# One decode-and-prefill layer on 8 cores: the sample tokens' state update moved from the mixer's slots to the feed-forward tiles

### What does this kernel compute?

```python
# hybrid_layer, for prompts (T = 2048, h0 = 0) and for sample tokens (T = 1, h0 = state_ssm)
hn = rmsnorm(x, norm1_w); z, xbc, dt_raw, v = split(hn @ w_in)
xbc = silu(causal_dwconv(xbc))                  # width 4; xs, bm, cm = split(xbc)
y_ssd, h_new = ssd_scan(xs, dt, a, bm, cm, h0)  # for T = 1: h_new = exp(dt*a)*h0 + (dt*x) B;  y = C . h_new
x = x + concat([rmsnorm(y_ssd * silu(z)), y_pool]) @ w_out
u = causal_dwconv(rmsnorm(x, norm2_w) @ w_up)   # width 3, 5632 channels
gate, val = split(u)
x = x + (silu(gate) * val) @ w_down             # then the final rmsnorm
```

### Which lines change?

The two instructions that form the new state leave the mixer's slots, and so does the store of it. The slots load a state, multiply by C and sum. The spread rows of dtx, the decay and B move to buffers that live on. In feed-forward tiles 1, 2 and 3, in pairs 2 to 17, a step loads the old state again into a buffer of its own (`Hf`), GpSimd forms dtx times B in a second one (`Tf`), VectorE forms the new state behind the pair's last tap, and it is stored.

```diff
                 e.tensor_reduce(y_r[:, s, rows], Pb, AX.X, ALU.add).then_inc(*h_dve.did(i, "y"))
-                wait(e, h_pool, i, "xb")
-                e.scalar_tensor_tensor(Hs[i % 2], Hs[i % 2], dec_r[:, s:s + 1], Tb,
-                                       ALU.mult, ALU.add).then_inc(*h_dve.did(i, "h"))
 
...
                 e.tensor_tensor(Pb, Hs[i % 2], bc(C_r[:].unsqueeze(1), [128, PC, NST]), ALU.mult).then_inc(*h_pool.did(i, "hc"))
-                wait(e, h_dve, i - 1, "h")
-                e.tensor_tensor(Tb, bc(dtx_r[:, s, rows].unsqueeze(2), [128, PC, NST]), bc(B_r[:].unsqueeze(1), [128, PC, NST]),
-                                ALU.mult).then_inc(*h_pool.did(i, "xb"))
 
...
             if i >= 2:
-                e.wait_ge(*h_st[i % 2].after(i - 2))
+                e.wait_ge(*h_pool.after(i - 2, "hc"))
             e.dma_start(out=Hs4[:, i % 2, :], in_=ssm_in[:, s, rows.start * NST:rows.stop * NST]).then_inc(*h_ld[i % 2].did(i))
 
-        def state_store(e, i):
-            s, rows = step_rows(i)
-            e.wait_ge(*h_dve.after(i, "h"))
-            e.dma_start(out=ssm_out[:, s, rows.start * NST:rows.stop * NST], in_=Hs4[:, i % 2, :]).then_inc(*h_st[i % 2].did(i))
-
         def sample_back(e, src, i, what):
 
-            e.wait_ge(*h_st[i].after(NIT - 2 + i))
+            e.wait_ge(*h_pool.after(NIT - 2 + i, "hc"))
             if what == "z":
...
     xb = sb(fst, "xb", [128, 2, D])
+    Hf = sb(fst, "Hf", [128, 2, PC * NST])
+    Tf = sb(fst, "Tf", [128, 2, PC * NST])
     xr = WA[:, up_at:up_at + 4 * D].bitcast(F32).rearrange("p (a b) -> p a b", a=2)
...
         return A[:, 3 * half + fc % 3, :]
+
+    UPDATES = {(t, fc): 16 * (t - 1) + fc - 2 for t in range(1, NT2) for fc in range(2, 18)}
+
+    def rows4(v):
+        return v.rearrange("p (a n) -> p a n", a=PC)
 
...
             e.activation(sq, sq, AF.Exp, scale=-0.5).then_inc(*dn_act.did(t, j, "rstd"))
+
+        def update_load(e, i):
+            s, rows = step_rows(i)
+            if i >= 2:
+                e.wait_ge(*h_st[i % 2].after(i - 2))
+            e.dma_start(out=Hf[:, i % 2, :], in_=ssm_in[:, s, rows.start * NST:rows.stop * NST]).then_inc(*g_ld[i % 2].did(i))
+
+        def update_store(e, i):
+            s, rows = step_rows(i)
+            e.wait_ge(*g_dve.after(i))
+            e.dma_start(out=ssm_out[:, s, rows.start * NST:rows.stop * NST], in_=Hf[:, i % 2, :]).then_inc(*h_st[i % 2].did(i))
+
+        def update_rows(e, t):
+            for i in range(16 * (t - 1), 16 * t):
+                update_store(e, i)
+                if i + 2 < NIT:
+                    update_load(e, i + 2)
+
+        def update_term(e, i):
+            s, rows = step_rows(i)
+            if i >= 2:
+                e.wait_ge(*g_dve.after(i - 2))
+            e.tensor_tensor(rows4(Tf[:, i % 2, :]), bc(dtx_r[:, s, rows].unsqueeze(2), [128, PC, NST]),
+                            bc(B_r[:].unsqueeze(1), [128, PC, NST]), ALU.mult).then_inc(*g_pool.did(i))
+
+        def update_state(e, i):
+            s, _ = step_rows(i)
+            e.wait_ge(*g_ld[i % 2].after(i))
+            e.wait_ge(*g_pool.after(i))
+            e.scalar_tensor_tensor(Hf[:, i % 2, :], Hf[:, i % 2, :], dec_r[:, s:s + 1], Tf[:, i % 2, :],
+                                   ALU.mult, ALU.add).then_inc(*g_dve.did(i))
 
...
                                     in_=st_ffn.rearrange("b k (q c p) -> c (b k) q p", c=4, p=128)[c]).then_inc(*stf_ld.did(c))
+                    update_rows(e, t)
                 load_residual(e, t, 0)
                 load_residual(e, t, 1)
+                if t == 0:
+                    update_load(e, 0)
+                    update_load(e, 1)
+                elif t < LAST:
+                    update_rows(e, t)
                 for j in range(4):
...
                         e.tensor_copy(halo2[:, cc, :], Rt(half, fc)[:, T2:T2 + 2]).then_inc(*up_pool.did(t, fc, half, "save"))
+                    if (t, fc) in UPDATES:
+                        update_term(e, UPDATES[t, fc])
 
...
                     tap(e, t, fc, 1, 1)
+                    if (t, fc) in UPDATES:
+                        update_state(e, UPDATES[t, fc])
                 gate_mult(e, t, 20)
...
```

More of the change, by code:

```diff
@@ L134, in build_pass @@
     eps_t = sb(st, "eps_t", [128, 1])
+    dtx_r = sb(st, "dtx_r", [128, 3, P])
+    dec_r = sb(st, "dec_r", [128, 3])
+    B_r = sb(st, "B_r", [128, NST])
     n1w = vecA[:, 0:8]
@@ L178, in build_pass @@
     h_pool = signal("h_pool")
+    g_ld = [signal(f"g_ld{i}", 16) for i in range(2)]
+    g_pool = signal("g_pool")
+    g_dve = signal("g_dve")
     h_dve = signal("h_dve")
@@ L295, in build_pass @@
     Hs = [Hs4[:, i, :].rearrange("p (a n) -> p a n", a=4) for i in range(2)]
-    Tb = Hs4[:, 2, :].rearrange("p (a n) -> p a n", a=4)
     Pb = Hs4[:, 3, :].rearrange("p (a n) -> p a n", a=4)
-    dtx_r = sb(ws, "dtx_r", [128, 3, P])
     y_r = sb(ws, "y_r", [128, 3, P])
-    dec_r = sb(ws, "dec_r", [128, 3])
-    B_r = sb(ws, "B_r", [128, NST])
     C_r = sb(ws, "C_r", [128, NST])
@@ L2090, in _ @@
                         rows_out(e, c - 2)
-                    state_store(e, i)
                     state_load(e, i + 2)
```

### What did one profiled run look like?

One profiled execution on the slowest core, in us unless ns is written; L12 is line 12 of the kernel. 1 busy time (PEld: TensorE's weight loads), 2 busy tenths in 40 slices (PEclk: granted clock), 3 DMA queues, 4 the chain that ended last, 5 costly groups with the idle time before them and its releaser, 6 DMA issues. The chain is left out here.

```text
span 1235.1 us, 30334 instructions; the slowest of 8 cores (1228.5 to 1235.1 us)
## 1 busy us (share of the span) xinstructions
PE 1087.5 (88%) x8103; PEld 646.4 (52%) x8103; DVE 886.0 (72%) x1719; ACT 843.1 (68%) x1864; POOL 414.9 (34%) x907
## 2 busy tenths in 40 slices
PE   3278879888999989998897889999999999989996
PEld 2156556566666666666664434444445444545542
DVE  2237788888887888888886449936993699369852
ACT  3178778787877777778786258846884688467731
POOL 4111434344333343443253048503640364023300
PEclk9979999999999999999999899999999999999998
DMA  9671192212212121122169869624002300221012
GB/s 163 121 101 35 40 175 80 84 60 91 74 49 83 53 96 69 53 79 75 57 128 176 160 150 160 98 69 137 1 1 85 120 1 2 86 78 35 2 46 86
DMA packets 55690, 100.66 MB, mean 82 GB/s; under 512 B 8065, under 2 KB 35641, under 8 KB 55412
## 3 DMA queue, kind: packets, MB, share of 16 engines
q0 software_dynamic: 20640, 30.07, 17.0%
q1 hardware_dynamic: 34166, 65.64, 16.4%
q10 hardware_dynamic: 718, 3.02, 0.9%
HBM read 104.09 MB, written 25.76 MB: 105 GB/s over the span
## 5 line engine op out<-in xcount | busy, mean ns | idle before, releaser
L2481 PE MATMUL ps<-hnA,WA 128*128 128x512 bf16 x1408 | 311.0, 381 | 6.3 <-DVE hnA L2246 4.0
L2239 DVE SCALAR_TENSOR_TENSOR A<-R,vecB,A 128x512 f32<-128x512 f32 x352 | 243.6, 747 | 35.4 <-ACT A L2385 28.1
L2481 PEld LDWEIGHTS ps<-hnA,WA 128*128 128x128 bf16 x1408 | 136.5, 98 | 170.0 <-issue 11.4
L1464 DVE SCALAR_TENSOR_TENSOR Acc<-Rst,vecA,Acc 128x256 f32<-128x256 f32 x384 | 171.7, 510 | 56.5 <-ACT Acc L1051 45.2
L490 PE MATMUL ps<-hnA,WA 128*128 128x256 bf16 x1280 | 173.7, 284 | 11.8 <-ACT Acc L1051 10.1
L2368 POOL COPY halo<-R 128x2 f32<-128x2 f32 x176 | 84.5, 480 | 281.0 <-ACT R L2384 274.9
L2294 PE MATMUL ps<-w_dn_sb,actT 128*128 128x512 bf16 x704 | 155.4, 379 | 1.8 <-DVE actT L2230 1.8
L490 PEld LDWEIGHTS ps<-hnA,WA 128*128 128x128 bf16 x1280 | 125.5, 101 | 40.7 <-issue 18.0
L2384 ACT ACTIVATE R<-ps 128x512 f32<-128x512 f32 x176 | 105.2, 598 | 54.5 <-PE ps L2481 41.6
L2385 ACT ACTIVATE A<-ps,vecB 128x512 f32<-128x512 f32 x176 | 136.1, 774 | 0.0
L1835 POOL COPY Rst<-halo 128x3 f32<-128x3 f32 x128 | 30.9, 243 | 292.7 <-DVE Acc L1464 277.2
(11 more groups left out here) (263 smaller groups left out, 1914.0 us busy)
## 6 DMA issues: line engine op xcount, KB each, us to landing
WA<-w_up POOLq DMA_DIRECT2D x10, 1024.0 KB, 23.0
xres<-x_p SPq DMA_DIRECT2D x16, 512.0 KB, 5.0
x2s<-xres SPq DMA_DIRECT2D x16, 512.0 KB, 2.9
WA<-x2s SPq DMA_DIRECT2D x16, 512.0 KB, 3.9
y_p<-WA SPq DMA_DIRECT2D x16, 512.0 KB, 3.3
xin<-x_p SPq DMA_DIRECT2D x14, 512.0 KB, 4.2
Hs<-st_ssm SPq DMA_DIRECT2D x48, 128.0 KB, 2.1
ssm_s<-Hs SPq DMA_DIRECT2D x48, 128.0 KB, 2.3
```

Of the source, the lines that this page charges most:

```text
L1464: e.scalar_tensor_tensor(Acc[n % 6], Rst[n % 4][:, k:k + T1], cw(k, CONV_ORDER[n % 16]), Acc[n % 6], ALU.mult, ALU.add).then_inc(*conv_dve ...
L2239: e.scalar_tensor_tensor(At(half, fc), Rt(half, fc)[:, k:k + T2], fw(k, cc), At(half, fc), ALU.mult, ALU.add).then_inc(*up_dve.did(t, fc, ...
L2481: m = e.matmul(ps[:, 2 * half + fc % 2, :].rearrange("p (a b) -> p a b", a=2), w_up_of(kc, cc), hnA[:, :, kc, :], start=kc == 0, stop=kc == 7)
```

### How fast was the old version?

| | before |
|---|---|
| median of 3 runs | 1238.13 us |
| the profiled execution's own time | 1236.62 us |
| its span (slowest core), cores 1228.5 to 1235.1 | 1235.1 us |
| TensorE matmul busy | 1087.5 us (88%) |
| VectorE busy | 886.0 us (72%) |
| ScalarE busy | 843.1 us (68%) |
| GpSimd busy | 414.9 us (34%) |

### What was expected?

The prediction took the mixer as bound by several engines in turn and VectorE as the new limit in the feed-forward tiles: 1238 - 8 (mixer) + 12 (tiles 1 and 2) + 2 (tile 3) = 1244 us, range 1231 to 1254.

### Did it help?

About level: a run takes 0.46% more time than it did.

| | before | after |
|---|---|---|
| median | 1238.01 us (11 runs) | 1242.37 us (11 runs) |
| ratio after / before | | 1.0046 (95% interval 1.003 to 1.0063) |
| the profiled execution's own time | 1236.62 us | 1242.79 us |
| its span, slowest core; all cores | 1235.1 us; 1228.5 to 1235.1 | 1241.2 us; 1231.0 to 1241.2 |
| mean of its 8 cores | 1232.5 us | 1236.2 us |

The change costs half a per cent, between 3.7 and 7.8 us by the interval. Three of the 11 executions of the kernel before, and some of those in the experiments, took 2% or more longer, in the experiments each time with a lower granted clock on the cores of one die; they count in the median of 1238.01 us, and in no ratio, interval or time of an experiment.

A forecast was written before the change was run, and what follows sets the result against it.

The forecast's parts named there:

- Where it arrives, VectorE has no room: Feed-forward tile 2's up-projection: VectorE already busy 9.70 of 10 us, so the update makes it the limit; 12 us for tiles 1 and 2.
- A pair would take 3.91 us with the update: Tiles 1 and 2: VectorE's 3.43 us per pair becomes 3.91 against TensorE's 3.54; 16 x 0.37 = 6 us in each.
- a little more: Tiles 1 and 2: allowance above 6 us each where GpSimd's product slows VectorE; no separate size given.
- The 97%: Tiles 1 and 2: share of TensorE's 3.54 us pair that VectorE needs before the update, giving 3.43 us.
- In tile 3 the pair would take 3.98 us: Tile 3: VectorE's 3.50 + 0.48 = 3.98 us is 0.13 over the 3.85 us pair; 16 pairs add 2 us.
- The transfers find an idle DMA: Feed-forward tiles: one state in and out per pair meets an idle DMA; no time added to the sum.
- a third of VectorE's 23 us reaches the end: Mixer: removing 48 VectorE instructions of 478 ns frees 23 us, of which a third shortens the kernel: minus 8 us.
- has room anyway: Mixer: removing 48 GpSimd instructions of 614 ns, 29 us, counts for nothing because GpSimd has room.
- The strongest way to the other side: Mixer: VectorE sets the pace, nearly all 23 us comes off against 14 added, about 1230 us; faster by over 0.2%: 0.25.

### Why the prediction came out, and why its terms did not

The forecast was 1244 us, slower; the time is 1242.37 us, slower by 0.46%. The direction held, and so did the mechanism in the feed-forward tiles; that of the mixer did not. That the total came so close is luck: the gain in the mixer was forecast 12 us too small and the cost in the tiles 10 us too small, and the two errors cancelled.

The main cause of the outcome: with the update in them, VectorE is the limit in the feed-forward tiles, and the tiles lost 23.8 us (390.57 to 414.34, tiles 1 to 3 summed), more than the 20.1 us that the mixer gained. With only the loads and stores there, the kernel took 1219.7 us. Adding VectorE's update makes the three tiles 9.7 us longer (389.7 to 399.4), adding GpSimd's product instead makes them 8.0 us longer (397.8), adding both 24.6 us (414.3). Both together cost more than the sum of the two, since VectorE had 0.20 us of room in a pair, and whichever comes first uses it up. (A pair is the tile's unit: 16 matmuls on TensorE, then four taps, which are multiply-and-add steps of the convolution, and a gate product on VectorE. 16 pairs of each of tiles 1, 2 and 3 carry an update.)

Step by step:

- *"Where it arrives, VectorE has no room", so it becomes the limit.* Right. TensorE fell from 10.00 to 9.21 of 10 us in tile 2, and VectorE rose from 9.70 to 10.00.
- *A pair would take 3.91 us with the update, 0.37 over TensorE's; 6 us in each of tiles 1 and 2.* This step failed in size: the pair took 4.00 us, 0.55 over TensorE's 3.45, 16 x 0.55 = 8.8 us, and the tiles grew by 10.7 and 11.1. Two terms were missing, and three were off. Missing: first, GpSimd's product, which had been put down as "a little more", takes nearly as much of VectorE as the update does: it grew from 0.61 to 1.73 us beside a busy VectorE and stretched one tap in each pair from 0.74 to 1.10 us. Without it a pair took 3.65 us, and 3.65 + 0.36 = 4.01 is the 4.00 measured. Second, the clock, below. Off: VectorE needs 3.25 us for a pair, not 3.43. The 97% was the share of time with an instruction on record, and the records overlap, each by nearly 0.1 us; catching up on waiting work in the kernel before, VectorE starts its gate products 3.25 us apart (865.66 to 868.91 below). For the same reason the update adds 0.40 us, not 0.48: 3.25 + 0.40 = 3.65. And TensorE's pace, 3.45 us, had been read as 3.54, from 77.83 us that hold a slow first pair of tile 2 (1.7 us over that of tile 1).

```profile
865.66 0.68 DVE L2230 TENSOR_TENSOR actT<-A 128x512 bf16<-128x512 f32 x1
866.26 2.73 DVE L2239 SCALAR_TENSOR_TENSOR A<-R,vecB,A 128x512 f32<-128x512 f32 x4
868.91 0.69 DVE L2230 TENSOR_TENSOR actT<-A 128x512 bf16<-128x512 f32 x1
```

- *In tile 3 the pair would take 3.98 us against TensorE's 3.85, so 2 us.* Right in size: 1.9 us, with most of the pairs at 4.00. Two errors cancelled in it: VectorE was put at 3.50 us without the update, and the product was left out.
- *The transfers find an idle DMA.* Right: with them alone the tiles were 389.7 us, against 390.6 before.
- *In the mixer, a third of VectorE's 23 us reaches the end, 8 us.* This step failed. With VectorE's update alone taken out, the kernel took 1215.7 us, and the feed-forward block started 20.7 us earlier: nearly all of it, not a third. The 23 us themselves (48 times the median of 0.478 us) were a fair price. By its total the group below is dearer, 32.4 us with a mean of 675 ns, as some updates take up to 1.37 us beside other GpSimd work. Taking the updates out didn't give all of that back: VectorE's busy time up to the feed-forward block fell by 22.1 us, as other VectorE instructions grew longer and records overlap. Nor was it the product that they ran into, since with the product alone taken out the group still took 31.8 us.

```profile
L1624 DVE SCALAR_TENSOR_TENSOR Hs<-Hs,dec_r 128x256 f32<-128x256 f32 x48 | 32.4, 675 | 0.9 <-POOL Hs L1888 0.6
```

- *GpSimd "has room anyway", so its 29 us of products count for nothing in the mixer.* False by itself: with the product alone taken out, the kernel took 1227.72 us, about 9 us less, and VectorE's instructions there became shorter by 8.4 us in all. In the change it made little difference: taking the update out gave a ratio of 0.9825 to the kernel before, taking the product out too gave 0.9831, and the feed-forward block started 1.4 us earlier. What holds the mixer then, with TensorE busy for 94% of the stretch from 250 to 550 us, was not tried.
- *The strongest way to the other side, VectorE setting the mixer's pace so that nearly all of 23 us comes off.* Its premise held: 20 us came off. The time did not end there only because the feed-forward tiles cost 23.8 us and not 14.

How much of the mixer's 20 us is TensorE's clock is open. Between 100 us and the start of the feed-forward block the granted clock was at its lower level for 27.7 us before the change and 19.2 us after it (means of the 8 cores); to a TensorE that is always busy, that is worth some 4 us (half of 8.5), and less where it waits.

A tile grew by more than VectorE's delay. In tile 1 VectorE's last tap ends 8.9 us later in the tile (89.1 against 80.2, means of 8 cores), the tile is 10.7 us longer. Most of the rest is TensorE's clock. TensorE in the changed kernel at the end of tile 1's up-projection (timeline, with the idle time before and what ended it):

```profile
908.61 4.05 PE L2322 MATMUL ps<-w_dn_sb,actT 128*128 128x512 bf16 x18
913.34 0.38 PE L2322 MATMUL ps<-w_dn_sb,actT 128*128 128x512 bf16 x1 [0.68 <-DVE actT L2258]
915.93 0.38 PE L2322 MATMUL ps<-w_dn_sb,actT 128*128 128x512 bf16 x1 [2.21 <-DVE actT L2258]
916.53 6.81 PE L2322 MATMUL ps<-w_dn_sb,actT 128*128 128x512 bf16 x23 [0.23 <-DVE actT L2258]
```

And in the kernel before:

```profile
919.34 4.48 PE L2294 MATMUL ps<-w_dn_sb,actT 128*128 128x512 bf16 x20
924.32 0.38 PE L2294 MATMUL ps<-w_dn_sb,actT 128*128 128x512 bf16 x1 [0.50 <-DVE actT L2230]
924.93 5.12 PE L2294 MATMUL ps<-w_dn_sb,actT 128*128 128x512 bf16 x23 [0.23 <-DVE actT L2230]
```

The same 23 matmuls take 6.81 us where they took 5.12. Two waits of 0.68 and 2.21 us came before them, and in the down projection the granted clock falls. Stretches of the changed kernel (columns: PE, PEld, DVE, ACT and POOL busy, granted clock, DMA share, GB/s):

```profile
910.00:915.00 5.00, 3.03 (x14) 1.08 (x12) 5.00 (x8) 3.33 (x6) 3.60 (x5) 1.00 0.01 2
915.00:920.00 5.00, 3.84 (x12) 1.53 (x13) 2.08 (x4) 4.70 (x8) 0.00 (x0) 0.74 0.00 0
920.00:925.00 5.00, 4.95 (x26) 2.71 (x26) 1.55 (x3) 3.08 (x6) 0.00 (x0) 0.92 0.01 3
```

A mean of 0.74 is part of the stretch at 2.4 GHz and part at 1.2. So 8.9 + 1.7 = 10.6 us, close to the 10.7 us by which tile 1 grew. Slow matmuls (over 0.45 us) at this place, the first 20 us of the down projection, are found in no core before; after the change they are found in tile 2 in all 8 cores, 8 or 9 of them, and in tile 1 in 7 cores. The eighth, core 4, has none in tile 1, and its tile 1 took 130.1 us where the others took 131.6 to 132.8. That core had the same waits, 0.69 and 2.21 us, and its 23 matmuls took the usual 5.12 us:

```profile
914.37 0.38 PE L2322 MATMUL ps<-w_dn_sb,actT 128*128 128x512 bf16 x1 [2.21 <-DVE actT L2258]
914.97 5.12 PE L2322 MATMUL ps<-w_dn_sb,actT 128*128 128x512 bf16 x23 [0.22 <-DVE actT L2258]
```

Over tiles 1 and 2 of all cores, a wait of 2.21 us stands here in the changed kernel and in those with the product or the update alone in the tiles, and the slow matmuls follow it in 42 of 48 cases; without it, before the change and with the transfers alone, in none of 32. So the fall comes with these waits, but not each time. No run took the waits away and left the rest.

On the stretched tap: the Trainium skill, page "SBUF — State Buffer", section "SBUF: two separate sides", says that VectorE and GpSimd share a pair of ports which one of them holds for a whole instruction, when VectorE has two inputs in SBUF and GpSimd reads SBUF. The trace agrees in kind: the 1.73 us product and the 1.10 us tap overlap, and with the product taken out no tap is long.

Last, the metric is the slowest core. The mean of the cores grew by only 3.7 us (1232.5 to 1236.2), while the time grew by 5.7 (0.46% of 1238). The time of the slowest core goes by the latest of them, and the cores now start the feed-forward block between 696.0 and 706.5 us, where it was 719.7 to 723.7. Why they lie further apart was not tried.

### What carries over to other kernels?

Before work is moved to "a stage with room", read that stage's second busiest engine at the pace of one iteration, and take its need from a place where it works without waiting. Here VectorE had 0.20 us left in each pair (3.45 - 3.25); the update took 0.40 and the stretched tap 0.36, so 0.55 us was paid in each of 32 pairs, with a slower TensorE clock on top. Price an instruction by the delay to the next start (0.40 us), not by its recorded duration (0.47 us), where records overlap. And price GpSimd work beside a busy VectorE as VectorE work: the product looked free by GpSimd's busy share of 34%, and it cost about 9 us in the mixer when the update was there too, and about 15 us in the tiles (399.4 to 414.3).

### What did the runs show of the hardware that was not expected?

- GpSimd's 128x256 product took 0.61 us (median) in the mixer, 1.13 us in the tiles without VectorE's update, and 1.73 us beside it; VectorE's tap next to it took 1.10 us where it otherwise takes 0.74.
- GpSimd's copies of 128x2 take 0.18 us at their fastest and 0.72 us beside VectorE's taps, which they do in the kernel before too.
- Behind waits of 0.68 and 2.21 us, 23 down-projection matmuls took 6.81 us in place of 5.12, with the granted clock at 0.74 over 5 us; in another core the same waits left them at 5.12. Behind a wait of 0.50 us in the kernel before, the clock stayed at 1.00.
- Reading the 6.3 MB of states of each core in the tiles and storing them there, at 81 GB/s in a stretch of tile 2 where there had been none, did not lengthen the tiles (389.7 against 390.6 us).
- The record of a VectorE instruction overlaps the next one's: four taps with 0.74 us each on record took 2.73 us together, and the next instruction started 2.65 us after the first tap.
